# Products of constants added on TensorE around the two recurrences of a hybrid transformer layer (one core)

## The edit

A helper, `dense`, issues products of constants: a 128x128 block of ones as weights against 256 or 512 columns of the constants' tile, into a PSUM bank that a later product with `start=True` writes anew. Nobody reads their results. It is called at the head of the mLSTM stage (7 products of 512 columns), ahead of the waits for steps 3 and 5 (12 and 3), ahead of the state updates (2), behind each state update and ahead of each output tile of the mLSTM (1 of 256 columns), at the head of the HGRN's grams (8 of 512, once the first channel block's logarithm is there), ahead of each gram from the third on (1 of 512), and ahead of the token product of each HGRN output tile (1 of 256).

```diff
+        def dense(e, bank, n, w=512):
+
+            c0 = CC["flip"][0]
+            for _ in range(n):
+                e.matmul(ps[:, bank, 0:w], ones, cst[:, c0:c0 + w], start=True, stop=True, skip_group_check=True)
...
             def pe(e):
+                dense(e, 7, 7)
                 e.wait_ge(S("ml_step"), 10 * l + 2)
...
                 e.matmul(ps[0:1, 0, 128:208], ones[:, 0:1], LF, start=True, stop=True).then_inc(S("ml_p"), 1)
+                dense(e, 7, 12)
                 e.wait_ge(S("ml_step"), 10 * l + 3)
...
                 mm.then_inc(S("ml_p"), 1)
+                dense(e, 7, 3)
                 e.wait_ge(S("ml_step"), 10 * l + 5)
...
                 e.wait_ge(S("ml_kto"), NJ * (l + 1))
+                dense(e, 7, 2)
                 for i in range(steps):
                     e.wait_ge(S("ml_vw"), 2 * (l * steps + i + 1))
...
                     mm.then_inc(S("ml_u"), 1)
+                    dense(e, 7, 1, 256)
                 e.wait_ge(S("ml_cs"), 4 * steps * (l + 1))
...
                 for m, j in enumerate(range(jo, NJ)):
                     if m:
                         e.wait_ge(S("ml_e"), ob + m)
+                    dense(e, 2, 1, 256)
                     for d in range(2):
...
                     if m >= g0 + 2:
                         e.wait_ge(S("hg_m"), m - 1)
+                        dense(e, 2 * (m % 2), 1)
                     if k == 0:
                         e.wait_ge(S("hg_q1"), backward_no(g))
...
+                e.wait_ge(S("hg_ln"), 4 * l + 1)
+                dense(e, 0, 8)
                 for n, (g, k) in enumerate(items):
                     if (g, k) in made:
                         gram(g, k)
...
                     if m >= 8:
                         e.wait_ge(S("hg_y"), ob + m - 7)
+                    dense(e, m % 8, 1, 256)
                     for h in range(H):
```

## What the kernel has to compute

```python
def _mlstm_out(state, chunk):
    c_mat, n_vec, m = state
    q, k, v, log_f, ig = chunk
    b = jnp.cumsum(log_f, axis=-1)
    d = jnp.where(seen, b[..., :, None] - b[..., None, :] + ig[..., None, :], -jnp.inf)
    inter = b + m[..., None]
    m_t = jnp.maximum(inter, d.max(axis=-1))
    w_tok = jnp.exp(d - m_t[..., None])
    w_st = jnp.exp(inter - m_t)
    s = jnp.einsum('bhtd,bhsd->bhts', q, k) * w_tok
    num = jnp.einsum('bhts,bhsv->bhtv', s, v) + w_st[..., None] * jnp.einsum('bhtk,bhkv->bhtv', q, c_mat)
    den = s.sum(axis=-1) + w_st * jnp.einsum('bhtk,bhk->bht', q, n_vec)
    return num / jnp.maximum(jnp.abs(den), jnp.exp(-m_t))[..., None]

def _hgrn_out(s_mat, chunk):
    q, k, v, log_f = chunk
    b = jnp.cumsum(log_f, axis=-2)
    dec = jnp.exp(jnp.where(seen, b[..., :, None, :] - b[..., None, :, :], -jnp.inf))
    a = jnp.einsum('bhtk,bhsk,bhtsk->bhts', q, k, dec)
    return jnp.einsum('bhts,bhsv->bhtv', a, v) + jnp.einsum('bhtk,bhkv->bhtv', q * jnp.exp(b), s_mat)
```

## Where the time went without the edit

| | |
|---|---|
| median of three runs | 4746.21 us (4740.34 to 4747.44) |
| profiled execution: time, span | 4739.24 us, 4737.4 us |
| mean granted TensorE clock | 0.888 |
| TensorE products, weight loads | 4108.7 us (87%), 2973.3 us |
| VectorE, ScalarE, GpSimd busy | 1524.6, 1020.1, 596.7 us |
| mLSTM, first and second layer | about 500 to 672 us, and 2975 to 3122 us |
| HGRN, first and second layer | about 672 to 905 us, and 3122 to 3345 us |

### Profiler output for the unedited kernel

The page is one execution under the profiler, slowest core; times in us unless marked ns, Lnnn a source line. Parts: engine busy times, 40 slices in busy tenths (PEclk is TensorE's granted clock), DMA queues, the critical chain, the costliest instruction groups (busy, mean ns, idle before and its releaser), DMA issues. The chain is left out here.

```text
span 4737.4 us, 54617 instructions
## 1 busy us (share of the span) xinstructions
PE 4108.7 (87%) x22108; PEld 2973.3 (63%) x22108; DVE 1524.6 (32%) x3095; ACT 1020.1 (22%) x2083; POOL 596.7 (13%) x712
## 2 busy tenths in 40 slices
PE   8999568779988689999997999558589985999998
PEld 3467568646654489999997468548356643444444
DVE  1011666655551411111111101656555524111111
ACT  2100221146661001111111200131366610000000
POOL 0000326420000000001110000336300000000000
PEclk9999655689999889999999999655799997999999
DMA  6433000000004357777774200000000033789896
GB/s 204 134 125 122 3 2 1 13 0 1 1 1 156 129 177 254 254 245 252 240 240 154 68 18 24 2 2 1 13 1 1 1 143 129 263 313 323 308 316 209
DMA packets 306014, 573.49 MB, mean 121 GB/s; under 512 B 27970, under 2 KB 62946, under 8 KB 304818
## 3 DMA queue, kind: packets, MB, share of 16 engines
q1 hardware_dynamic: 295092, 533.38, 32.0%
q0 software_dynamic: 10752, 37.75, 3.6%
HBM read 533.27 MB, written 37.83 MB: 121 GB/s over the span
## 5 line engine op out<-in xcount | busy, mean ns | idle before, releaser
L2088 PE MATMUL ps<-arena 128*128 128x160 f32 x4096 | 560.9, 300 | 3.6 <-DVE arena L2181 3.6
L2088 PEld LDWEIGHTS ps<-arena 128*128 128x128 f32 x4096 | 558.6, 190 | 4.0 <-issue 3.8
L2124 PE MATMUL ps<-arena 128*128 128x512 f32 x1024 | 444.4, 595 | 2.9 <-DVE arena L2181 2.9
L544 PE MATMUL ps<-arena 128*128 128x256 f32 (+3 forms) x1856 | 384.0, 368 | 0.0
L1632 PE MATMUL ps<-arena 96*128 96x512 f32 (+1 forms) x800 | 336.6, 557 | 50.4 <-ACT arena L1382 48.0
L544 PEld LDWEIGHTS ps<-arena 128*128 128x128 f32 x1856 | 332.4, 191 | 63.1 <-issue 20.9
L2124 PEld LDWEIGHTS ps<-arena 128*128 128x128 f32 x1024 | 195.3, 191 | 249.1 <-issue 249.1
L1382 ACT ACTIVATE arena<-ps,small 128x512 f32<-128x512 f32 (+1 forms) x400 | 275.9, 696 | 317.0 <-DVE small L1551 301.7
L488 PE MATMUL ps<-arena 128*128 128x512 f32 (+1 forms) x896 | 336.6, 535 | 1.8 <-DMA arena<-in_w_in 1.8
L1235 PE MATMUL ps<-arena 64*128 64x64 f32 (+1 forms) x2160 | 225.0, 401 | 124.2 <-POOL arena L1003 97.4
L1235 PEld LDWEIGHTS ps<-arena 64*128 64x128 f32 x2160 | 220.0, 313 | 129.4 <-issue 105.9
(11 more groups left out here) (335 smaller groups left out, 4566.0 us busy)
## 6 DMA issues: line engine op xcount, KB each, us to landing
arena<-in_ex_w_gate SPq DMA_DIRECT2D x64, 2048.0 KB, 8.0
arena<-in_ex_w_up SPq DMA_DIRECT2D x64, 2048.0 KB, 13.0
arena<-in_ex_w_down SPq DMA_DIRECT2D x64, 2048.0 KB, 10.0
arena<-in_ada_w SPq DMA_DIRECT2D x42, 1024.0 KB, 7.1
arena<-in_w_in SPq DMA_DIRECT2D x20, 512.0 KB, 4.9
xnd<-arena SPq DMA_DIRECT2D x18, 512.0 KB, 2.8
arena<-in_w_out SPq DMA_DIRECT2D x4, 2048.0 KB, 10.4
arena<-in_ada_w SPq DMA_DIRECT2D x3, 2048.0 KB, 8.2
```

What stands on the lines that cost most here:

```text
L544: mm = e.matmul(ps[:, 4 + m % nb, c0:c1], hT[:, k, j * P:(j + 1) * P], tview(n)[:, k, c0:c1], start=k == 0, stop=k == KD - 1)
L2088: mm = e.matmul(ps[:, 3 + f % 3, 256 * n:256 * n + tw], w[:, k, f * P:(f + 1) * P], XT[:, k, 0:tw], start=k == 0, stop=k == KD - 1)
L2124: mm = e.matmul(ps[:, 2 + 2 * h + n, :], XT[:, k, 0:P], w[:, k, 512 * h:512 * h + 512], start=k == 0, stop=k == KD - 1)
```

## Expected

TensorE was taken to bound both recurrences almost alone, at the low clock. Gains of 54 us (grams), 36 us (output tiles) and perhaps 10 us (setup) made 100 us, 4646 us; about half was expected: 4690 us, range 4620 to 4830.

## Timing with the edit

Slower: a run takes 1.2% more time than it did.

| | before | after |
|---|---|---|
| median | 4746.82 us (4740.34 to 4751.45, 4 runs) | 4806.21 us (4801.71 to 4808.17, 4 runs) |
| ratio | 1 | 1.0125, 95% interval 1.0107 to 1.0142 |
| profiled execution: time, span | 4739.24, 4737.4 us | 4807.1, 4805.3 us |
| mean granted clock | 0.888 | 0.905 |
| TensorE products, weight loads | 4108.7, 2973.3 us | 4258.7, 2992.2 us |

The change costs 59 us. The granted clock went up on the whole, and the kernel became slower. TensorE's busy time grew by 150.0 us, because the 194 constant products (388 records) are 230.7 us of work.

A forecast was written before the change was run, and what follows sets the result against it.

The forecast's parts named there:

- What bounds the recurrences: mLSTM output stretch and HGRN grams: TensorE bounds both almost alone at the low clock, busy 97.67 of 104 and 165.99 of 185 us.
- Products at the head of a recurrence are nearly free: Head of each recurrence: products fall into waits of 15.5, 14.6 and 44.2 us; twelve at low clock would take 20.9 us.
- A third of each gram's time is full products, so the clock will hold in most of the grams: HGRN grams: a raised clock was expected in most grams, little of the output tiles, giving about half the 100 us gain.
- The size of the gain for each gram: HGRN two-tile grams at 2.4 GHz: 2.6 us with the dense product against 3.46 us, saving 0.85 us each.
- a one-tile gram, called even: HGRN grams: the 16 one-tile grams were to break even.
- The forecast's 54 us in the grams: HGRN grams: 64 two-tile grams saving 0.85 us each, 54 us, if the clock goes up.
- The mLSTM output tiles: mLSTM output: tiles of 10.4 us shrink towards VectorE's 6.7 us; 2 us from each of 18 tiles, 36 us.
- The strongest way to the other side: Grams and output tiles: clock stays at 0.50, costing 132 + 16 us less some slack, about 4860 us; slower had chance 0.36.

## Review

### Why the prediction was wrong

The forecast was 60 us faster, and the change made the kernel 59 us slower (4746.8 to 4806.2 us). The main cause is the product of 512 columns ahead of each HGRN gram: without these products, the rest of the change kept, the kernel took 1.0020 of the time before instead of 1.0125, so they are about 50 of the 59 us. They lose because for 27 of the 56 full two-tile grams the granted clock was 0.50, where the period of gram and product was 5.61 us against 3.46 us before, and win too little at 1.00, where it was 2.99 us.

**What bounds the recurrences: right.** TensorE was said to bound both at the low clock. At 0.50 the grams became slower by all of what was put into TensorE's stream: 2.15 us for each gram, with a product that takes 2.00 us.

**Products at the head of a recurrence are nearly free: right.** The waits of 15.5 and 14.6 us ahead of the mLSTM's first steps shrank to 8.1 and 2.8 us. With the mLSTM part alone the kernel took 1.0012 of the time before. The twelve products ahead of the second of these waits ran mostly at the full clock (0.89 on the mean), in 11.86 us, and not in the 20.9 us that the low clock would have meant.

**A third of each gram's time is full products, so the clock will hold in most of the grams: this step failed.** Holding was argued and raising was not looked at, nor what takes the clock away. The mix (64-row grams, each with its constant product) held 1.00 for 21 us without a break, and for 80 us in a kernel with some of its waits filled. But one wait of 4.15 us, for GpSimd's preparation of the next groups, ended it, and from then on 37 us of the same mix, TensorE busy 37.00 of 37 us, left it at 0.50. It came back only behind the transposes of keys at 787 us, the first 128-row work there other than the constant products. The trace before had both halves of this: a wait of 4.96 us at the same place, and 64-row grams that were busy without pause at 0.50. It was also read a little too well: the rise at 776 us was put down to 3 us of full 128-row products, but only 1.9 us of such work ran there, then a 64-row gram, and the clock reached 1.00 at 779.5 us, before that gram had ended. The question that the forecast left out is at which clock each run of grams begins. "TensorE: Matmul & The Clock Gate" in the Trainium skill, section "HAM oscillation — how this bites in real kernels", tells the same of another kernel, where waits between bursts of products put the clock back each time. The trace agrees in this, with the wait of 4.15 us here; that busy time at the low clock need not bring it back is what the 37 us show.

**The size of the gain for each gram: nearly twice too large.** A gram at the full clock was put at 1.73 us and its constant product at 0.87 us, half of the low clock's figures, 2.6 us in all. They measured 1.93 and 1.06 us. Grams by themselves are not twice as fast at the full clock either (two took 3.79 us in the trace before), and the constant product took 0.90 us in a row of its kind (four in 3.60 us): between grams both are a little slower. So the saving for a gram at 1.00 is 3.46 - 2.99 = 0.47 us and not 0.85 us, and a one-tile gram, called even, loses: 2.10 us (877.52 to 879.62 us) against 1.73 us. At the low clock the product measured 2.00 us, where 1.74 us was said. A sum with these figures, all 64 two-tile and 16 one-tile grams taken as full ones: 27 x 2.15 - 37 x 0.47 + 16 x 0.37 = 58 - 17 + 6 = 47 us, and the two stretches grew by 47 us. That the two agree so closely is luck: six of the grams that count as gains ran at 1.00 before too and pay for their product in full, the eight first grams of a group have half the products, and against that TensorE's idle time in the two stretches, which the sum leaves out, fell from 40.1 to 25.5 us.

**Even with the clock held the gain isn't there.** With further constant products in all the waits the first layer's grams ran at a granted clock of 0.98 from end to end, 0.57 before, and took 153.7 us against 155.9 us. The whole kernel was at 1.0020 of the time before. In the second layer, with three grams still at 0.50, it was 129.5 us against 133.9 us. The forecast's 54 us in the grams would not have come with a perfect clock.

**The mLSTM output tiles: the gain was not there.** 2 us for each of 18 tiles were hoped for, halved later. They start 2.5 us earlier in the first layer (564.6 against 567.1 us), and the last start of their products is 2.0 us later (674.6 against 672.6 us). The clock was 0.55 in that stretch against 0.50; the product of 256 columns in each tile changed the clock little, and of seven tiles between 582 and 656 us five took 10.9 us where they had taken 10.0 us, and two, in which the clock rose, 9.5 us.

**A term left out: the token products of HGRN.** Eight of these come in a row, each with 256 constant columns ahead. Ahead of them TensorE waits 4.67 us in the first layer; they ran at 0.50, with a period of 2.56 us against 1.74 us before, 0.82 us more each. The time from the last gram to the attention stage grew by 6.7 and 9.7 us. In the second layer these products had run at the full clock before (7.33 us for all eight) and ran at the low one after. With all the waits among the grams filled this loss stayed, 6.7 and 9.8 us, more than the 6.6 us that the two gram stretches then won. A kernel without the constant products ahead of the token products, and with the others kept, was not run.

**The strongest way to the other side was the right one, in part.** It said that the clock stays at 0.50 in every gram, about 4860 us, 114 us more than before. It did so in 27 of the 56 full two-tile grams, and the loss was about half of that.

What stays open: how long a wait has to be for the clock to be lost. It fell behind single waits of 1.33 us and more in grams alone, 1.45 us and more with 256 columns, 1.79 us and more with 512, and behind several short ones (2.0 us idle in 5.2 us); but it also stayed at 1.00 through waits of 1.74 us ahead of a constant product, and through several waits of 2.41 us ahead of 128-row products, while another wait of 2.41 us of the same kind, at 784 us in the kernel before, took it away. Two through which it stayed, in the kernel before:

```profile
3255.20 2.02 PE L1258 MATMUL ps<-arena 128*128 128x128 f32 x16 [2.41 <-DVE arena L1157]
3261.60 2.02 PE L1258 MATMUL ps<-arena 128*128 128x128 f32 x16 [2.41 <-DVE arena L1157]
...
3251.00:3263.00 12.00, 7.17 (x75) 6.51 (x74) 5.84 (x12) 2.53 (x8) 0.00 (x0) 1.00 0.01 2
```

The runs give the direction and no bound.

### What to carry to other kernels

Constant products were nearly free only in waits, and a wait is also where the clock was lost: put them there, and look at the granted clock at the beginning and the end of each run of real work, not at its mean, which here rose from 0.888 to 0.905 in a slower kernel. Where work is added in a busy stretch to hold the clock, compare the two periods, gain at the full clock and price at the low one (here 0.47 us won against 2.15 us lost): by these two figures, as an estimate, it must hold in more than four of five grams to pay at all. Halving all durations for the full clock overrates it; read the period of a mixed loop from a place where both kinds alternate.

### What the runs showed of the hardware

- A busy TensorE is not enough for the full clock. The mix of 64-row products with one 128-row product of 512 columns per gram stayed at 0.50 through 37 us of unbroken work, and with 256 columns through 51 us, and held 1.00 for 21 us when it began at 1.00. Five 128-row products of 512 columns in a row (6.47 us) raised it.
- 64-row products on the two halves of the array held 1.00 by themselves for 12 us, with waits of at most 0.25 us.
- The length of a wait did not decide alone: the clock fell behind 1.33 us among 64-row products and stayed through some waits of 2.41 us ahead of 128-row products.
- A float32 product of 128x512 between grams took 1.06 us at 1.00 and 2.00 us at 0.50. A gram of 16 products of 64 rows took 1.93 us and 3.61 us in that company, and 3.46 us at 0.50 in its own.
